# A hybrid encoder layer with routed experts: the second side's first gate and up weights, fetched before or after the routing

## The chip, the cores and the metric

The kernel runs on 1 core of one Trainium2 chip. The metric is the device time of one execution in microseconds. The core has five engines (TensorE, VectorE, ScalarE, GpSimd and SyncE), each with an instruction stream of its own, and 16 DMA engines, which work off transfers that the streams issue.

## The reference, cut to what matters

One layer of an encoder runs over 1024 prompt tokens and 8 sequences of 16 sample tokens, 1152 tokens in all, of width 1024. Four recurrent mixers come first; then a mixture of 16 experts of width 512, of which each token takes two; then a norm. All is fp32. The change touches the experts alone:

```python
scores = jax.nn.sigmoid(h.astype(f32) @ router_w.astype(f32))
sel = (scores + router_bias.astype(f32)).reshape(T, N_EXPERT_GROUPS, EXPERTS_PER_GROUP)
grp_score = jnp.sum(lax.top_k(sel, TOP_K)[0], axis=-1)
g_idx = jnp.argmax(grp_score, axis=-1)
in_grp = jnp.take_along_axis(sel, g_idx[:, None, None], axis=1)[:, 0]
expert = g_idx[:, None] * EXPERTS_PER_GROUP + lax.top_k(in_grp, TOP_K)[1]
...
return (jax.nn.silu(xb @ w_gate[e]) * (xb @ w_up[e])) @ w_down[e]
```

Which expert a block of tokens gets depends on the data: the assignments are sorted by expert, and each expert's share is padded to whole blocks (of 32 in the kernel).

## The kernel before

The mixers fill the first 1840 us. Then TensorE works through the output projection in three slices of tokens (512, 512 and 128), and behind each slice come the norm, the router's logits and the turning of the normed activations into rows, a chunk of 128 tokens after the other. These rows are what the experts gather from later, by token, so they go to HBM first (`h_rows`):

- TensorE transposes half a chunk (`half_rows`, L1696), ScalarE copies it to one of two buffers (`act_half`, L2194: `htok[c % 2]`), and SyncE stores each whole chunk (L1125). A buffer can be filled again only when the store of the chunk two before has landed (`m_hst`, L2192). Chunks 4 to 8 come at the end, back to back.
- Behind the last chunk TensorE counts tokens by expert (L1742 and on), and VectorE turns the counts into positions, step by step with TensorE. It signals SyncE and GpSimd by a count on `m_route`: `ROUTE_E0` when the experts of the blocks are known (`eint`, L3065), `ROUTE_IDX` when the gather's indices are (L3104).
- The padded blocks are 88 of 32 tokens. They are worked in 44 steps (`NST`) of two blocks, one on each "side": side 1 takes blocks 0 to 43, side 2 blocks 44 to 87. Each side has a weight buffer (`wset[0]`, `wset[1]`) of 12288 columns: gate at 0, up at 4096, down at 8192. Each third is fetched as two pieces of 1 MB.
- A step takes the gate and up matmuls of both sides (L1804, 128 of them, in four quarters, each of which waits for its piece), then the down matmuls of the step before (L1788). A step's pieces are fetched again only where the expert of that side is another one (`cond`, L1176 and L1182), each as soon as TensorE has used the piece before.

All fetches and stores of SyncE named here go, in its program's order, through SyncE's own queue. The order there, around the change:

- `h_rows` stores of chunks 0 to 3; after chunk 3 the gate and up pieces of expert 0 to side 1 (L1131), ahead of the routing, since block 0 nearly always has expert 0; stores of chunks 4 to 8; the store of the gate rows (L1133).
- Wait for `ROUTE_E0`; read the two first experts; fetch side 2's gate and up pieces of its first expert (L1146). Then for each of the four pieces wait until both sides have landed, and fetch side 1's again if its expert isn't 0 (L1151).
- Fetch side 1's down pieces (L1155, after a wait for `m_ht`); wait for `ROUTE_IDX`; fetch side 2's down pieces (L1159); fetch the gate vector to all partitions (L1162, 512 KB); wait for `ROUTE_TAB`; then the loop over the steps.

GpSimd gathers 128 rows for two steps at a time (L2460) from `ROUTE_IDX` on; TensorE turns them (L1773) and ScalarE copies them (L2244) before the first gate matmul.

Of the kernel before, what the change touches and what calls it, by code (L numbers as in the profile page):

```python
# [9 lines left out]
ALU = mybir.AluOpType  # L10
# [6 lines left out]
KD = D // P  # L17
# [7 lines left out]
NE = 16  # L25
BLK = 32
NGB = ((2 * T + NE * (BLK - 1)) // BLK + 3) // 4
NST = 2 * NGB
NB = 2 * NST
EPS = 1e-6  # L30
Q5 = 8
# [9 lines left out]
def _cst(name, n):  # L41
    CST[name] = (sum(v[1] for v in CST.values()), n)
# [3 lines left out]
_cst("neg_prompt", P); _cst("neg_sample", P); _cst("last", P); _cst("row", NSEQ); _cst("tri", 16)  # L46
_cst("token", NT); _cst("block", NB); _cst("before", NE)
NCST = sum(v[1] for v in CST.values())
# [193 lines left out]
def build(nc, A):  # L242

    with ExitStack() as ctx:
        def sb(name, shape):
            return ctx.enter_context(nc.sbuf_tensor(name, shape, F32))

        def sem(name):
            return ctx.enter_context(nc.semaphore(name))
# [5 lines left out]
        cond = sb("cond", [P, 72])  # L255
# [15 lines left out]
        def cut(start, n):  # L271
            assert start + n <= ARENA
            return arena[:, start:start + n]
# [12 lines left out]
        def bank(b, n=512, w=1):  # L286
            return psum[:, 512 * b:512 * b + n]
# [61 lines left out]
        e_wg, e_wu, e_wd = [[sem("e_w%s%d" % (w, i)) for i in range(2)] for w in "gud"]; e_x = [sem("e_x%d" % i) for i in range(2)]  # L349
# [174 lines left out]
        dsti = small[:, 72 + 2 * NGB:72 + 3 * NGB].bitcast(INT)  # L524
        erow = hist[0:1, 170:170 + 2 * NB].rearrange("p (a j) -> p a j", j=NB)
        eint = hist[0:1, 352:352 + 2 * NB].bitcast(INT).rearrange("p (a j) -> p a j", j=NB)
        at_j = cut(G0 + 144 * 8, 18 * NGB).rearrange("p (q j) -> p q j", j=NGB)
        fold_j, ids = hist[:, 530:530 + NGB], cut(G0 + 144 * 8 + 18 * NGB, P)
        at_r = cut(19456, 18 * P).rearrange("p (q r) -> p q r", r=P)
        assert G0 + 144 * 8 + 18 * NGB + P <= 31232 + 12288 and 352 + 2 * NB <= 530 and NGB <= 32  # L530

        WSET = 31232
        wset = [cut(0, 12288), cut(WSET, 12288)]
# [460 lines left out]
        def _(sp):  # L994
# [55 lines left out]
            for u in range(UNIT[("gate2", 0, 1)], UNIT[("xc", 0, 0)]):  # L1050
# [11 lines left out]
                if u in state_load:  # L1062
                    i = state_load[u]
# [43 lines left out]
            for b, (e, p, h) in enumerate(BLOCKS):  # L1107
# [6 lines left out]
                if b % 4 == 3:  # L1114
                    i = b % 8 // 4
# [7 lines left out]
            for c, t0 in enumerate(CHUNK_AT):  # L1123
                sp.wait_ge(m_htok, 2 * c + 2)
                sp.dma_start(h_rows[t0:t0 + P, :], htok[c % 2]).then_inc(m_hst[c % 2], 16)  # L1125
                if c == 3:
                    sp.wait_ge(o_fill, 3 * KD)
                    for at, done in ((0, e_wg), (4096, e_wu)):
                        for q in range(2):
                            a = at + 2048 * q  # L1130
                            sp.dma_start(wset[0][:, a:a + 2048], A["moe"][0][:, a:a + 2048]).then_inc(done[q], 16)  # L1131
            sp.wait_ge(m_htok, 2 * NT + 1)
            sp.dma_start(gate_rows, gate_t).then_inc(m_grow, 16)  # L1133
            sp.wait_ge(m_route, ROUTE_E0)

            def part_expert(j, i):

                e = sp.value_load(eint[:, 0, NST * i + j:NST * i + j + 1], min_val=0, max_val=NE - 1)
                return A["moe"][bass.ds(e, 1)].rearrange("a p c -> (a p) c")

            first = [part_expert(0, i) for i in range(2)]
            e0 = sp.value_load(eint[:, 0, 0:1], min_val=0, max_val=NE - 1)
            for at, done in ((0, e_wg), (4096, e_wu)):
                for q in range(2):
                    a = at + 2048 * q
                    sp.dma_start(wset[1][:, a:a + 2048], first[1][:, a:a + 2048]).then_inc(done[q], 16)  # L1146
            for at, done in ((0, e_wg), (4096, e_wu)):
                for q in range(2):
                    a = at + 2048 * q
                    sp.wait_ge(done[q], 32)  # L1150
                    sp.dma_start(wset[0][:, a:a + 2048], first[0][:, a:a + 2048], cond=(e0 > 0)).then_inc(done[q], 16)  # L1151
            sp.wait_ge(m_ht, 2 * NT)
            for q in range(2):
                a = 8192 + 2048 * q
                sp.dma_start(wset[0][:, a:a + 2048], first[0][:, a:a + 2048]).then_inc(e_wd[q], 16)  # L1155
            sp.wait_ge(m_route, ROUTE_IDX)
            for q in range(2):
                a = 8192 + 2048 * q
# [6 lines left out]
            now = None  # L1165
            for j in range(NST + 1):
                then = None
                if j + 1 < NST:
                    then = ([part_expert(j + 1, i) for i in range(2)],
                            [sp.value_load(eint[:, 1, NST * i + j + 1:NST * i + j + 2], min_val=0, max_val=1) for i in range(2)])  # L1170
                    for at, used, done in ((0, e_g, e_wg), (4096, e_u, e_wu)):
                        for q in range(2):
                            sp.wait_ge(used, 2 * j + q + 1)
                            for i in range(2):
                                a = at + 2048 * q
                                sp.dma_start(wset[i][:, a:a + 2048], then[0][i][:, a:a + 2048], cond=(then[1][i] > 0)).then_inc(done[q], 16)  # L1176
                if 1 <= j < NST:
                    for q in range(2):
                        sp.wait_ge(e_d, 2 * (j - 1) + q + 1)
                        for i in range(2):  # L1180
                            a = 8192 + 2048 * q
# [14 lines left out]
        def _(pe):  # L1196
# [19 lines left out]
            for n in range(3):  # L1216
                for j in range(3):
                    c = 3 * n + j
# [67 lines left out]
            for c in range(NT):  # L1286
# [46 lines left out]
                for lv, steps in enumerate(STEPS[c], 1):  # L1333
                    n, at = STAGE0[c] + lv - 1, STEP0[c][lv - 1]
# [249 lines left out]
            for i in range(4):  # L1584
# [34 lines left out]
                for q in range(4):  # L1619
                    j = 4 * i + q  # L1620
# [124 lines left out]
            for c in range(NT):  # L1745
# [6 lines left out]
            pe.wait_ge(m_route, ROUTE_POS)  # L1752
            nc.tensor.matmul(bank(7)[0:1, 256:256 + NB], ones[0:16, 0:1], cmpB[0:16, 0:NB],
                             start=True, stop=True).then_inc(m_turn, 1)
# [13 lines left out]
            def turn_block(j):  # L1768
                pe.wait_ge(e_x[j % 2], 16 * (j // 2 + 1))
                if j:  # L1770
                    pe.wait_ge(e_xc, j)
                for k in range(KD):
                    last = nc.tensor.transpose(bank(2 + k // 4)[:, P * (k % 4):P * (k % 4 + 1)],  # L1773
                                               xg[j % 2][:, k * P:(k + 1) * P], ident)
                last.then_inc(e_xt, 1)
# [18 lines left out]
            for j in range(NST):  # L1794
                pe.wait_ge(e_xc, j // 2 + 1)
                x = xT[j // 2 % 2]
                for w, ready, s in ((0, e_wg, e_g), (1, e_wu, e_u)):
                    for q in range(2):
                        pe.wait_ge(ready[q], 32 * (j + 1) + 16)
                        for k in range(4 * q, 4 * q + 4):  # L1800
                            for i in range(2):
                                for h in range(2):
                                    o, a = 64 * i + 32 * h, P * k + 64 * i + 32 * (j % 2)
                                    last = nc.tensor.matmul(bank(w)[o:o + 32, 0:256], x[:, a:a + 32],  # L1804
                                                            wset[i][:, 4096 * w + 512 * k + 256 * h:4096 * w + 512 * k + 256 * (h + 1)],
                                                            start=(k == 0), stop=(k == KD - 1))
                        last.then_inc(s, 1)
                if j % 2 and j + 1 < NST:
                    turn_block((j + 1) // 2)
                if j:  # L1810
                    down_step(j - 1)
                pe.wait_ge(e_hid, j + 1)
                for k in range(2):
                    last = nc.tensor.transpose(bank(4)[:, k * P:(k + 1) * P], ehid[:, k * P:(k + 1) * P], ident)
                last.then_inc(e_ht, 1)
# [663 lines left out]
        def _(dve):  # L2479
            V = Steps(dve, s_dve)  # L2480
            tt, ts, stt = nc.vector.tensor_tensor, nc.vector.tensor_scalar, nc.vector.scalar_tensor_tensor
# [16 lines left out]
            for n in range(3):  # L2498
                a = slice(n * N3, (n + 1) * N3)
# [83 lines left out]
            for c in range(NT):  # L2583
# [27 lines left out]
                for h in range(GH):  # L2611
                    a = slice(h * P, (h + 1) * P)
# [222 lines left out]
            for m in range(4):  # L2835
                a, b, r = l_aa[m % 2], l_i[m % 2], l_r[m % 2]
                first = slice(NP_TOK, T, SLEN)
# [221 lines left out]
            V.then(tt(ecol[:, 2:3], bank(7)[0:16, 200:201], ecol[:, 1:2], ALU.add))  # L3059
            V.then(ts(cmpB[0:16, 0:NB], c_("block", 0, NB)[0:16], ecol[:, 2:3], None, ALU.is_ge), m_route)  # L3060
            V.then(ts(nblk, hd(tot_to, NE)[:, :, NT - 1], 1.0 / BLK, (BLK - 1.0) / BLK - 0.498, ALU.mult, ALU.add))
            V.then(ts(nblk, nblk, ROUND, None, ALU.add))
            dve.wait_ge(m_turn, TURN_POST)
            V.then(ts(erow[:, 0, :], bank(7)[0:1, 256:256 + NB], NE - 1.0, None, ALU.min))
            V.then(nc.vector.tensor_copy(eint[:, 0, :], erow[:, 0, :]), m_route)  # L3065
            V.then(ts(nblk, nblk, ROUND, None, ALU.subtract))
            V.then(nc.vector.tensor_tensor_scan(nblk_to, ones[:, 0:NE], nblk, 0.0, ALU.mult, ALU.add))
# [69 lines left out]
            for s in range(NT + 2):  # L3137
                if s < NT:
                    c = CHUNKS[s]
# [7 lines left out]
                if 1 <= s < NT + 1:  # L3147
                    i = s - 1
# [9 lines left out]
                if s >= 2:  # L3158
                    i = s - 2
# [153 lines left out]
```

## Time and profile before

| what | us |
|---|---|
| median of 3 runs | 2526.44 |
| lowest and highest | 2526.21, 2530.12 |
| profiled execution, device time | 2521.97 |
| its span | 2520.2 |
| TensorE busy in the span | 2355.8 (93%) |
| VectorE, ScalarE, GpSimd busy | 1279.7, 817.3, 897.3 |

Mean granted TensorE clock of the profiled execution: 0.984. In the chain that ended last TensorE has 73% of the span, DMA 9%, VectorE 9%, ScalarE 4%. Times in the trace are microseconds from the start of the span. A chain is read downwards: each row is what the next one had to wait for.

### The profile page before, as it was taken

The numbers are of one execution on the slowest core, as the hardware profiler recorded it, in microseconds if no ns is written. First come the engines' busy times: TensorE is split into PE (matmuls) and PEld (weight loads), VectorE is DVE, ScalarE is ACT, GpSimd is POOL, SyncE is SP. The second block draws the span as 40 slices with busy tenths as digits, with TensorE's granted clock in tenths as the row PEclk, the third lists the DMA queues.
The fourth block names the chain that finished last, engine by engine and source line by source line (L and its number), as shares of the span: only waits on it lengthen the run. The fifth ranks groups of instructions, "written<-read, shape, count | busy, mean of one in ns | idle before, by whom it ended". The sixth has DMA issues, their size and how long they took to land.

```text
span 2520.2 us, 42314 instructions
## 1 busy us (share of the span) xinstructions
PE 2355.8 (93%) x16568; PEld 1600.9 (64%) x16568; DVE 1279.7 (51%) x2068; ACT 817.3 (32%) x1598; POOL 897.3 (36%) x816
## 2 busy tenths in 40 slices
PE   5999999999999999999899999999987999889994
PEld 3555787777777777776677767775464444434443
DVE  5337566666336566785959936895352101101115
ACT  3132223232222233325378732221142222222224
POOL 0001443443666556765945446661000000000003
PEclk9999999999999999999999999999988999999997
DMA  8231111112212212421201234433037556866436
GB/s 334 86 148 67 46 55 51 53 56 88 91 50 74 67 46 82 162 88 34 90 29 39 91 131 158 142 126 126 1 143 279 192 204 256 323 234 268 149 134 234
DMA packets 83402, 316.84 MB, mean 126 GB/s; under 512 B 10428, under 2 KB 37636, under 8 KB 59396
## 3 DMA queue, kind: packets, MB, share of 16 engines
q1 hardware_dynamic: 71108, 280.57, 30.4%
q0 software_dynamic: 8928, 22.03, 2.5%
q10 hardware_dynamic: 3168, 11.54, 1.1%
q8 instruction: 132, 2.16, 0.3%
q14 instruction: 66, 0.54, 0.1%
HBM read 711.76 MB, written 63.71 MB: 308 GB/s over the span
## 4 chain that ended last, share of the span: by engine, by line
PE 73%; DMA 9%; DVE 9%; ACT 4%; issue 3%; POOL 2%; SPq 1%; DVEq 0%; ACTq 0%; POOLq 0%
PE psum L836 24%; PE psum L1804 9%; PE psum L724 9%; PE psum L612 8%; DMA arena<-in_moe 7%; PE psum L1659 5%; PE psum L1788 4%; PE psum L1386 2%; ACT arena L2134 1%; PE psum L1274 1%; PE psum L636 1%; PE psum L1773 1%; PE psum L1248 1%; DMA arena<-in_qkv 1%; PE psum L1601 1%
## 5 line engine op out<-in xcount | busy, mean ns | idle before, releaser
L836 PE MATMUL psum<-arena 128*128 128x288 f32 x3360 | 863.2, 410 | 19.8 <-POOL arena L2320 6.6
L836 PEld LDWEIGHTS psum<-arena 128*128 128x128 f32 x3360 | 623.1, 191 | 202.0 <-issue 20.0
L1804 PE MATMUL psum<-arena 128*32 128x256 f32 x5632 | 323.2, 385 | 32.0 <-DMA arena<-in_moe 30.8
L1804 PEld LDWEIGHTS psum<-arena 128*32 128x32 f32 x5632 | 177.8, 111 | 163.8 <-DMA arena<-in_moe 38.2
L724 PE MATMUL psum<-arena 128*128 128x288 f32 x896 | 217.4, 406 | 0.0
L612 PE MATMUL psum<-arena 128*128 128x384 f32 x624 | 206.0, 489 | 2.9 <-issue 2.9
L724 PEld LDWEIGHTS psum<-arena 128*128 128x128 f32 x896 | 170.2, 190 | 47.2
L2450 POOL DMA_INDIRECT y_raw<-arena,small x22 | 23.5, 1068 | 486.0 <-PE psum L1773 414.6
L2333 POOL TENSOR_TENSOR arena<-arena,cst 128x288 f32<-128x288 f32 (+1 forms) x204 | 180.2, 886 | 29.9 <-ACT arena L930 9.7
L2253 ACT ACTIVATE arena<-psum 32x512 f32<-32x512 f32 x174 | 102.4, 589 | 227.5 <-PE psum L1788 226.0
L612 PEld LDWEIGHTS psum<-arena 128*128 128x128 f32 x624 | 117.1, 190 | 88.3 <-issue 10.4
L1788 PE MATMUL psum<-arena 128*32 128x512 f32 x1408 | 160.5, 594 | 9.8 <-DMA arena<-in_moe 9.2
L924 ACT ACTIVATE cst<-psum 128x288 f32<-128x288 f32 x192 | 78.8, 412 | 252.3 <-PE psum L836 232.9
L3130 DVE TENSOR_TENSOR arena<-arena,psum 128x256 f32<-128x256 f32 x44 | 18.5, 421 | 276.8 <-PE psum L1804 188.7
L930 ACT ACTIVATE arena<-psum 128x288 f32<-128x288 f32 (+2 forms) x186 | 74.2, 403 | 214.1 <-PE psum L836 213.5
L1659 PE MATMUL psum<-arena 128*128 128x512 f32 (+1 forms) x384 | 126.0, 487 | 0.3 <-issue 0.3
L2366 POOL TENSOR_TENSOR cst<-arena,cst 128x288 f32<-128x288 f32 x48 | 43.4, 903 | 189.2 <-ACT cst L924 188.8
L686 DVE SCALAR_TENSOR_TENSOR arena<-arena,vec 128x1024 f32<-128x1024 f32 x72 | 106.8, 1483 | 2.5
L1788 PEld LDWEIGHTS psum<-arena 128*32 128x32 f32 x1408 | 43.0, 110 | 98.3 <-issue 86.0
L1659 PEld LDWEIGHTS psum<-arena 128*128 128x128 f32 x384 | 63.1, 191 | 60.7 <-issue 60.4
L2460 POOL DMA_INDIRECT arena<-h_rows,hist x22 | 21.4, 973 | 207.3 <-DVE hist L3107 171.5
L3124 DVE TENSOR_TENSOR arena<-arena 128x1024 f32<-128x1024 f32 x22 | 27.0, 1225 | 123.5 <-ACT arena L2253 123.4
(610 smaller groups left out, 3406.0 us busy)
## 6 DMA issues: line engine op xcount, KB each, us to landing
arena<-in_moe SPq DMA_DIRECT2D x532, 1024.0 KB
arena<-in_gate SPq DMA_DIRECT2D x28, 1024.0 KB, 5.3
arena<-in_ada SPq DMA_DIRECT2D x12, 2048.0 KB, 9.7
gate_raw<-arena SPq DMA_DIRECT2D x128, 144.0 KB, 1.8
arena<-gate_raw SPq DMA_DIRECT2D x32, 576.0 KB, 4.0
y_rows<-arena ACTq DMA_DIRECT2D x22, 512.0 KB
arena<-in_br SPq DMA_DIRECT2D x8, 1024.0 KB, 6.9
y_save<-arena SPq DMA_DIRECT2D x3, 2304.0 KB, 9.2
```

What stands on the lines that cost most here:

```text
L612: last = nc.tensor.matmul(pset(s)[:, n, :], w[:, kk, :], src[:, kk, n * N3:(n + 1) * N3], start=(kk == 0), stop=(kk == K - 1))
L686: nc.vector.scalar_tensor_tensor(out=dst[:, 0:NP_TOK], in0=a, scalar=w, in1=dst[:, 0:NP_TOK], op0=ALU.mult, op1=ALU.add)
L724: last = nc.tensor.matmul(block_bank(b, i), w[:, k, :], x[:, k, :], start=(k == 0), stop=(k == 1))
L836: last = nc.tensor.matmul(bank(6 + i % 2)[:, 0:NQ4], w[:, k, :], x[:, k, :], start=(k == 0), stop=(k == 3))
L924: nc.scalar.activation(partial(u)[{1: 0, 2: 1, 4: 2, 5: 0}[j]], src, ACT.Copy).then_inc(u_ev, 1)
L930: last = nc.scalar.activation(dst, x, ACT.Copy)
L1386: last = nc.tensor.matmul(bank(1 + f)[:, hs[e]], cPS[:, hs[h]], gX[h] if i else gXT[h], start=True, stop=True)
L1659: last = nc.tensor.matmul(bank(u % 4)[:, 0:w], wo[m // 4][:, m % 4, k, :], merged[:, k, t0:t0 + w], start=(k == 0), stop=(k == KD - 1))
L1788: last = nc.tensor.matmul(bank(6 + j % 2)[o:o + 32], ehT[:, a:a + 32], wset[i][:, 8192 + 1024 * k + 512 * h:8192 + 1024 * k + 512 * (h + 1 ...
L1804: last = nc.tensor.matmul(bank(w)[o:o + 32, 0:256], x[:, a:a + 32], wset[i][:, 4096 * w + 512 * k + 256 * h:4096 * w + 512 * k + 256 * (h ...
L2253: last = nc.scalar.activation(yr[s % 2][64 * i + 32 * b:64 * i + 32 * b + 32, 512 * h:512 * (h + 1)], bank(6 + b)[64 * i + 32 * h:64 * i + ...
L2333: last = add(dst, dst, part, ALU.add)
```

## The change

A constant `MID = NE // 2 = 8` is added. Right behind the `h_rows` store of chunk 4, SyncE waits for the scaled last slice (`o_mul`) and the router's scores (`m_sc`) and fetches the gate and up pieces of expert 8 to side 2. VectorE writes a flag, whether side 2's first expert isn't 8, ahead of `ROUTE_E0`. Behind `ROUTE_E0`, where side 2's pieces were fetched, both sides now have a fetch on a condition: side 2 if the flag says that it isn't expert 8, side 1 if its expert isn't 0. The waits of TensorE on the pieces are counted up by 16, since both sides now have two counted fetches ahead of step 0.

```diff
+MID = NE // 2
...
                             sp.dma_start(wset[0][:, a:a + 2048], A["moe"][0][:, a:a + 2048]).then_inc(done[q], 16)
+                if c == 4:
+                    sp.wait_ge(o_mul, 3 * KD)
+                    sp.wait_ge(m_sc, 1)
+                    for at, done in ((0, e_wg), (4096, e_wu)):
+                        for q in range(2):
+                            a = at + 2048 * q
+                            sp.dma_start(wset[1][:, a:a + 2048], A["moe"][MID][:, a:a + 2048]).then_inc(done[q], 16)
...
             first = [part_expert(0, i) for i in range(2)]
-            e0 = sp.value_load(eint[:, 0, 0:1], min_val=0, max_val=NE - 1)
-            for at, done in ((0, e_wg), (4096, e_wu)):
-                for q in range(2):
-                    a = at + 2048 * q
-                    sp.dma_start(wset[1][:, a:a + 2048], first[1][:, a:a + 2048]).then_inc(done[q], 16)
-            for at, done in ((0, e_wg), (4096, e_wu)):
-                for q in range(2):
-                    a = at + 2048 * q
-                    sp.wait_ge(done[q], 32)
-                    sp.dma_start(wset[0][:, a:a + 2048], first[0][:, a:a + 2048], cond=(e0 > 0)).then_inc(done[q], 16)
+            other = [sp.value_load(eint[:, 0, 0:1], min_val=0, max_val=NE - 1),
+                     sp.value_load(eint[:, 1, 0:1], min_val=0, max_val=1)]
+            for i in (1, 0):
+                for at, done in ((0, e_wg), (4096, e_wu)):
+                    for q in range(2):
+                        a = at + 2048 * q
+                        sp.wait_ge(done[q], 32)
+                        sp.dma_start(wset[i][:, a:a + 2048], first[i][:, a:a + 2048], cond=(other[i] > 0)).then_inc(done[q], 16)
...
-                        pe.wait_ge(ready[q], 32 * (j + 1) + 16)
+                        pe.wait_ge(ready[q], 32 * (j + 2))
...
             V.then(ts(erow[:, 0, :], bank(7)[0:1, 256:256 + NB], NE - 1.0, None, ALU.min))
+            V.then(ts(eint[:, 1, 0:1], bank(7)[0:1, 256 + NST:257 + NST], float(MID), None, ALU.not_equal))
             V.then(nc.vector.tensor_copy(eint[:, 0, :], erow[:, 0, :]), m_route)
```

## Rows read from the trace of the kernel before

**Rows 1.** The chain that ended last, 1863 to 1975 us: start, length, what.

```profile
1875.02 3.17 DMA h_rows<-arena
...
1879.38 2.63 DMA h_rows<-arena
...
1883.05 0.49 PE psum L1742 x2
...
1902.69 5.03 DMA arena<-h_rows,hist
...
1910.84 9.20 PE psum L1804 x128
1920.65 12.15 DMA arena<-in_moe
1932.85 1.93 PE psum L1804 x32
```

**Rows 2.** SyncE's issues in order of time: start, first to last issue, line.

```profile
1859.99 1.97 SPq L1131 DMA_DIRECT2D arena<-in_moe  x4
1875.02 8.51 SPq L1125 DMA_DIRECT2D h_rows<-arena  x5
...
1889.89 2.09 SPq L1146 DMA_DIRECT2D arena<-in_moe  x4
1895.06 9.03 SPq L1151 DMA_DIRECT2D arena<-in_moe  x4
1904.29 0.88 SPq L1155 DMA_DIRECT2D arena<-in_moe  x2
1905.36 1.32 SPq L1159 DMA_DIRECT2D arena<-in_moe  x2
1906.73 1.01 SPq L1162 DMA_DIRECT2D arena<-gate_rows  x1
1914.84 20.66 SPq L1176 DMA_DIRECT2D arena<-in_moe  x16
```

**Rows 3.** ScalarE in order of time, 1855 to 1912 us; in brackets the idle time before.

```profile
1873.70 0.18 ACT L2227 ACTIVATE arena<-psum 128x16 f32<-128x16 f32 x1
...
1878.27 1.09 ACT L2194 ACTIVATE arena<-psum 128x512 f32<-128x512 f32 x2 [1.93 <-DMA h_rows<-arena]
...
1882.10 1.09 ACT L2194 ACTIVATE arena<-psum 128x512 f32<-128x512 f32 x2 [1.40 <-DMA h_rows<-arena]
```

**Rows 4.** Busy time by stretch: us, PE, PEld, DVE, ACT, POOL, clock, DMA share, GB/s.

```profile
1892.00:1901.00 9.00, 6.28 (x68) 4.17 (x65) 8.28 (x24) 4.85 (x9) 0.00 (x0) 1.00 1.00 421
1901.00:1904.00 3.00, 1.87 (x14) 1.40 (x14) 2.05 (x12) 1.68 (x3) 1.12 (x1) 1.00 0.17 71
...
1908.00:1914.00 6.00, 4.89 (x40) 2.88 (x43) 0.00 (x0) 2.31 (x2) 0.94 (x1) 0.50 1.00 397
```

**Rows 5.** Line L1125 between 1874 and 1884 us: its five stores' landing.

```profile
DMA to landing us min/median/max: 2.6/2.7/3.2
```

**Rows 6.** Line L949, a store of 144 KB on SyncE: one about 1040, one issued at 1053.43 us.

```profile
DMA to landing us min/median/max: 1.8/1.8/1.8
...
DMA to landing us min/median/max: 8.1/8.1/8.1
```

**Rows 7.** The issue just ahead of it on SyncE, and its size and landing.

```profile
1049.39 0.43 SPq L1058 DMA_DIRECT2D rows<-in_lru_w  x1
...
rows<-in_lru_w SPq DMA_DIRECT2D x1, 512.0 KB, 11.7
```

**Rows 8.** The gathers of line L2460: the first, the second, all 22: landing.

```profile
DMA to landing us min/median/max: 5.0/5.0/5.0
...
DMA to landing us min/median/max: 10.3/10.3/10.3
...
DMA to landing us min/median/max: 4.2/6.7/12.8
```

**Rows 9.** VectorE, 1855 to 1912 us: one of its chain of small steps.

```profile
1887.79 0.17 DVE L3066 TENSOR_SCALAR cst<-cst 128x16 f32<-128x16 f32 x1
```

## The prediction

> **What bounds the kernel now.** TensorE bounds the span as a whole, but the change lies in the one stretch where it doesn't, the passage from the output projection to the experts. I read the chain that ended last over that passage [rows 1], then the issues of SyncE in order of time [rows 2]. The chain goes through the stores of chunks 4 and 6 of `h_rows` (1875.02, and 1879.38 to about 1882.0), the counting on TensorE (from 1883.05), VectorE's positions, the first gather (1902.69, 5.03 us), step 0's gate and up matmuls (1910.84 to 1920.04), and then a wait for step 1's weights, which ends at 1932.80. No link of it is the fetch that the change moves forward. That fetch (L1146) is issued from 1889.89 on, and the waits behind it are over when the last issue of L1151 has gone, at 1895.06 + 9.03 = 1904.1 [rows 2]. The matmuls that need it start 6.7 us later, since their activations come later. So the fetch is hidden already, with 6.7 us to spare, and asking for it earlier takes nothing off the chain directly. Two things remain to be costed: what it does to the queue where it lands, and what its absence does to the queue that it leaves.
>
> **Is the guess right?** Counting the assignments with the reference on its own inputs (its default seed) gives experts 0 to 8 these blocks of 32: 4, 6, 5, 4, 4, 5, 6, 5, 6. The first eight take 39, so expert 8 has blocks 39 to 44, and side 2 begins at block 44. The first expert is 8, for one step, and 9 from step 1 on. The guess holds; the second fetch should be skipped.
>
> **Part 1, the fetch behind the store of chunk 4.** Its own wait is free: the scores were written by 1873.88 [rows 3], before the store of chunk 4 at 1875.02 [rows 2]. It then puts 4.19 MB ahead of the stores of chunks 5 to 8. ScalarE can't fill a buffer again until the store two chunks before has landed, and it waits for that already: 1.93 us ahead of chunk 6 and 1.40 us ahead of chunk 8 [rows 3]. These stores land 2.6 to 3.2 us after their issue [rows 5], with nothing ahead of them.
>
> What do they take behind a large transfer? The nearest rows are two equal stores of 144 KB in the same queue. One with nothing ahead landed in 1.8 us. The other, issued at 1053.43, took 8.1 us and landed at 1061.5 [rows 6]; the load issued ahead of it at 1049.39 landed after 11.7 us, at 1061.1 [rows 7]. So a store of SyncE doesn't pass what it issued before.
>
> The four pieces take, from first issue to last landing, no more than from 1889.89 to 1904.09 less about 0.6 for the sequencer's last steps: 13.6 us [rows 2]. Their bytes alone take 4.19 MB by 421 GB/s = 10.0 us [rows 4]. Issued at 1875.02 + 0.35, they have landed at 1889.0. Chunk 5's store, issued behind them, and chunk 6's each add 0.52 MB by 421 GB/s = 1.25 us, so chunk 6's lands at 1891.5. Before, ScalarE took up chunk 8 at 1882.10 [rows 3] after a landing at 1882.0. That is **+9.4 us** on the chain at this point. Bounds: with the bytes alone behind chunk 4's store (lands 1878.2, +10.0, +2.5 = 1890.7, less some overlap of its landing) +8.0; with a straggling DMA engine +10.5. Nothing else uses the time: TensorE's count of experts stands in its program behind the last of these transposes, VectorE waits for that count, SyncE and GpSimd for VectorE. In particular the experts' flags, the gather, and step 0 all move by the whole of it.
>
> **Part 2, the flag.** One more small VectorE operation ahead of `ROUTE_E0`, in a chain without gaps: 0.17 us and its hand-over [rows 9], **+0.2 us**. SyncE reads one more value and issues eight skipped fetches in place of four true and four skipped ones; each skipped one takes a few tenths of a us, and this is over long before `ROUTE_IDX`, behind which the gather goes out at 1902.69 [rows 1], 12.8 us after the first issue of L1146 [rows 2], so it costs nothing. TensorE's changed wait costs nothing.
>
> **Part 3, what the old place is spared.** Side 1's down pieces (L1155) stood behind the waits of L1151, to 1904.1. Now they go out 3 to 5 us after `ROUTE_E0` and have landed before `ROUTE_IDX`. Side 2's (L1159) still wait for `ROUTE_IDX`, and now they are issued at once with it; before, they went out at 1905.36, behind L1155 [rows 2]. The first gather waits for the same signal, so 2.1 MB now compete with it. The first gather took 5.0 us, its rows moving while the DMA engines had room (share 0.17 in 1901 to 1904 [rows 4]); the second, wholly beside weights (share 1.00), 10.3; the median of 22 is 6.7 [rows 8]. Ends: 0 and +5.3. I take the median, since only 2 MB stand beside it instead of 4 and more: **+1.8 us**. The Trainium skill, "DMA: Bandwidth & Descriptors", section "Queues, rings and completion order", says that a DMA engine alternates between its queues packet by packet. By that rule, with the packet counts for both, the gather would get a third of the bytes and the price would be 2.5 us; no row here shows the split for this gather.
>
> So step 0 starts 9.4 + 0.2 + 1.8 = 11.4 us later, at 1922.2.
>
> Step 1 gets some of it back. Its pieces (side 2 changes to expert 9) were asked for from 1915.3 on (1914.84 [rows 2] is the issue for side 1, skipped; side 2's I put 0.4 us behind it), when the down pieces and the gate vector (4.7 MB, issued from 1904.29 to 1906.73 [rows 2]) were still in the queue ahead of them; the DMA engines were full (share 1.00, 397 GB/s in 1908 to 1914 [rows 4]) and the last piece landed at 1932.8 [rows 1], 17.5 us after the first was asked for. Now half of that load is gone long before and the rest finishes at about 1920, while the first piece of step 1 is asked for at 1915.3 + 11.4 = 1926.7. With a free queue the four need 13.6 us, as above: 1940.3. The last quarter of step 1 (1.93 us) starts 1940.3 - 1932.8 = **7.5 us** later than before. The give-back is 11.4 - 7.5 = 3.9 us. From there on every step has the same pieces and the same waits, shifted.
>
> **Sum.** +7.5 us. Against the profiled execution's own numbers: span 2520.2 to 2527.7, device time 2521.97 to 2529.5. The median of the runs lies 4.5 us above the profiled one; I add the difference to the median: 2526.44 + 7.5 = **2533.9 us**. With the ends of the terms: least 8.0 + 0.2 + 0 - 3.9 = +4.3; most 10.5 + 0.2 + 5.3 - 3.9 = +12.1.
>
> **Rivals.**
> First, on the other side, not slower: the stores are not held up, because stores and loads move side by side on the DMA engines and the small one lands early. It decides at the landing of chunk 5's store: if that lands by 1880, as the stores of [rows 5] would, ScalarE loses nothing. Then the chain moves by 0.2 + 1.8 = 2.0 us, step 1's pieces are asked for at 1917.3 with a queue that has emptied, land at 1930.9 instead of 1932.8, and the time is 1.9 us less: 2524.5. For it speaks that HBM writes and reads are different directions; against it [rows 6] and [rows 7], where a store and a load of the same queue show it straight. Where the store is held up for half of the fetch, +3 to +5 comes out. The Trainium skill ("DMA: Bandwidth & Descriptors", "Queues, rings and completion order") says that completion is not in the order of issue for one issuing engine; by it, such an early landing could be. The 8.1 us row speaks against it for this kind of store. Chance 0.15 for both forms together.
>
> Second, the guess misses, because the order of equal scores or the rounding makes block 44 another expert's. Then the second fetch goes out some 2.5 us after `ROUTE_E0`, the down pieces stand behind it as before, and there is no give-back: 9.4 + 0.2 and 0.6 for the extra read: +10.2, 2536.6. Step 1 shows one changed side in the trace (it waits), which fits 8 then 9, but also others. Chance 0.03.
>
> Third, TensorE's granted clock. It was 0.50 in 1908 to 1914 [rows 4], after the idle time ahead of the gather, and step 0 took 9.20 us where four quarters at the 1.93 us of step 1's last make 7.7 [rows 1]. With 11 us more of idleness ahead, step 0 and the turning could run at the low level (1.2 GHz) throughout. A quarter at 2.4 GHz takes 1.93 us [rows 1], so step 0 is at most 4 by 3.9 = 15 us, of which only its first quarter and part of the others delay the asking for step 1: +3 us more, +10.5, 2536.9. The opposite is as possible: the low stretch can fall into the new idle time and be over at step 0, -1 us. Chance of the slow form 0.12.
>
> **How the numbers follow.** Forecast 0.70; not held up or half 0.15; miss 0.03; low clock 0.12. About 0.2% (5.05 us) is what a measurement of this kernel can tell from no change. Of the forecast's 0.70, with ends +4.3 and +12.1 and the runs' own spread of 4 us, I put 0.55 beyond +5.05 and 0.15 within. Slower: 0.55 + 0.03 + 0.12 = 0.70. The first rival is within 0.2% in nearly all its forms: same 0.15 + 0.11 = 0.26, faster 0.04. Range: from 2526, which leaves out most of the first rival's early landing, to 2540 (the most of the terms, +12.1, and a little of the clock): 2526 to 2540.
>
> **What would show it.** In the profile of the changed kernel: ScalarE (L2194) waits about 9 to 11 us for `h_rows` ahead of chunk 7 or 8, and the count L1742 starts near 1892.5 instead of 1883.05. The landings of L1125 in that stretch have a maximum over 10 us. SyncE's two issues of L1155 come before the gather. The first gather takes 6 to 8 us. Step 1's wait for `in_moe` ends about 18 us after step 0 starts instead of 22, and all steps behind it are shifted by the same 7 to 8 us. The prediction is wrong if L1125's landings stay at 3 us (first rival), if four more 1 MB fetches appear behind `ROUTE_E0` (second), or if later steps take back more than 4 us.

## The result, and the profile after

The changed kernel takes 2537.14 us (median of 9 runs, 2533.68 to 2541.18) against 2526.44 us (9 runs, 2523.10 to 2530.54). The ratio is 1.0040 (95% interval 1.0031 to 1.0049), which is +10.1 us (7.8 to 12.4): slower, by more than the 0.2% that can be told from no change. The forecast was +7.5 us with a range of 2526 to 2540.

The profiled execution has a span of 2536.0 us against 2520.2. Its first 1870 us contain nothing of the change and are up to 3.4 us off the ones of before, so all that follows is measured from the store of chunk 4, the last point that both kernels reach in the same way: 1875.02 before [rows 1], 1876.50 after.

The chain that ended last, changed kernel, 1863 to 1995 us (start, length, what; "SPq" is SyncE issuing a transfer, `in_moe` the experts' weights; L1126 is the store of the rows, L1139 the new fetch, L1748 the count, L1810 the gate and up matmuls); it answers to [rows 1]:

```profile
1876.50 0.33 SPq L1126
...
1878.85 0.71 SPq L1139
1879.60 12.99 DMA h_rows<-arena
...
1895.56 0.48 PE psum L1748 x2
...
1915.41 8.49 DMA arena<-h_rows,hist
...
1927.03 9.90 PE psum L1810 x128
1937.55 8.24 DMA arena<-in_moe
1945.83 1.93 PE psum L1810 x32
```

Chunk 5's store is issued right behind the fetch, at 1879.60, and takes 12.99 us to land, where the stores of [rows 5] took 2.6 to 3.2. ScalarE shows the wait as idle time (in brackets), which answers to [rows 3]. The first row is chunk 6, which waits for chunk 4's store as before; the second is chunk 7, which waits for chunk 5's:

```profile
1880.00 1.09 ACT L2200 ACTIVATE arena<-psum 128x512 f32<-128x512 f32 x2 [2.18 <-DMA h_rows<-arena]
1892.67 1.09 ACT L2200 ACTIVATE arena<-psum 128x512 f32<-128x512 f32 x2 [11.59 <-DMA h_rows<-arena]
```

SyncE's issues in order of time, changed kernel, which answer to [rows 2]:

```profile
1903.29 3.03 SPq L1157 DMA_DIRECT2D arena<-in_moe  x8
1906.52 0.90 SPq L1161 DMA_DIRECT2D arena<-in_moe  x2
1914.69 0.85 SPq L1165 DMA_DIRECT2D arena<-in_moe  x2
```

Eight fetches on a condition go through in 3.03 us (L1157), side 1's down pieces follow at 1906.52 (L1161), and side 2's stand until 1914.69 (L1165), 0.7 us ahead of the gather. The busy time by stretch says whether the eight moved anything (us, PE, PEld, DVE, ACT, POOL, clock, DMA share, GB/s; the stretches are answers to [rows 4]):

```profile
1887.00:1892.00 5.00, 0.00 (x0) 0.00 (x0) 0.00 (x0) 0.00 (x0) 0.00 (x0) 0.50 0.98 325
1892.00:1897.00 5.00, 3.67 (x31) 3.16 (x31) 0.37 (x1) 2.44 (x5) 0.00 (x0) 0.50 0.46 189
...
1902.00:1907.00 5.00, 4.84 (x31) 2.99 (x29) 4.42 (x18) 4.42 (x8) 0.00 (x0) 1.00 0.01 2
```

From 1902 to 1907 the DMA engines have a share of 0.01: the second fetch is skipped, the guess of expert 8 holds. From 1887 to 1892 no compute engine has anything to do while the DMA engines have 0.98: that idle time is the price of the change.

### The profile page after: what moved, and what is told of

Read it like the earlier page. It is cut to its first block, busy times and chain, and to the rows that moved or that the text cites. A ratio compares the mean times of both kernels' runs of the same rounds, so it can differ in the third digit from the quotient of the medians.

```text
span 2536.0 us, 42323 instructions
## 1 busy us (share of the span) xinstructions
PE 2359.2 (93%) x16568; PEld 1600.0 (63%) x16568; DVE 1279.7 (50%) x2069; ACT 817.0 (32%) x1598; POOL 895.5 (35%) x816
## 4 chain that ended last, share of the span: by engine, by line
PE 72%; DMA 9%; DVE 9%; ACT 4%; issue 3%; POOL 2%; SPq 1%; DVEq 0%; ACTq 0%; POOLq 0%
PE psum L837 24%; PE psum L1810 9%; PE psum L725 9%; PE psum L613 8%; DMA arena<-in_moe 7%; PE psum L1665 4%; PE psum L1794 4%; PE psum L1392 2%; ACT arena L2140 1%; PE psum L1280 1%; PE psum L637 1%; PE psum L1779 1%; PE psum L1254 1%; POOL arena L2339 1%; DMA arena<-in_qkv 1%
## 5 line engine op out<-in xcount | busy, mean ns | idle before, releaser
L837 PE MATMUL psum<-arena 128*128 128x288 f32 x3360 | 863.7, 410 | 19.3 <-ACT cst L925 6.8
L837 PEld LDWEIGHTS psum<-arena 128*128 128x128 f32 x3360 | 623.1, 191 | 201.9 <-issue 19.5
L1810 PE MATMUL psum<-arena 128*32 128x256 f32 x5632 | 325.1, 386 | 29.0 <-DMA arena<-in_moe 27.9
L1810 PEld LDWEIGHTS psum<-arena 128*32 128x32 f32 x5632 | 178.2, 111 | 161.6 <-DMA arena<-in_moe 39.0
L3137 DVE TENSOR_TENSOR arena<-arena,psum 128x256 f32<-128x256 f32 x44 | 18.5, 421 | 279.2 <-PE psum L1810 190.7
```

Of the source, the lines that this page charges most:

```text
L837: last = nc.tensor.matmul(bank(6 + i % 2)[:, 0:NQ4], w[:, k, :], x[:, k, :], start=(k == 0), stop=(k == 3))
```

## The experiments

Since runs of the same kernel differ by several us, each verdict rests on both the timed ratio and the passage in the trace. Five numbers are read off the chain of each kernel: the count of experts (L1742 of before) from chunk 4's store; the first gather; the start of step 0 from chunk 4's store; from there to the start of step 1's last quarter; and their sum. "Ratio" is that to the kernel before, with its interval.

| kernel | count | gather | step 0 | to step 1's last quarter | sum | ratio |
|---|---|---|---|---|---|---|
| before | 8.0 | 5.0 | 35.8 | 22.0 | 57.8 | 1 |
| before, profiled again | 7.9 | 4.8 | 34.7 | 21.7 | 56.3 | |
| changed | 19.1 | 8.5 | 50.5 | 18.8 | 69.3 | 1.0040 (1.0031 to 1.0049) |
| fetch behind the last store | 8.1 | 8.8 | 39.0 | 18.6 | 57.6 | 1.0004 (0.9992 to 1.0016) |
| half behind chunk 4, half behind the last | 16.0 | 8.6 | 47.6 | 18.5 | 66.1 | 1.0023 (1.0014 to 1.0032) |
| GpSimd's queue | 14.0 | 8.4 | 45.4 | 18.7 | 64.0 | 1.0011 (1.0001 to 1.0022) |
| changed, down pieces held | 19.3 | 4.5 | 46.7 | 19.5 | 66.2 | 1.0026 (1.0014 to 1.0038) |
| behind the last store, held | 7.9 | 5.2 | 36.0 | 19.3 | 55.4 | 0.9996 (0.9986 to 1.0006) |
| wrong guess | 20.9 | 8.9 | 51.9 | 18.7 | 70.6 | 1.0064 (1.0043 to 1.0084) |
| behind chunk 6 | 8.7 | 10.6 | 41.7 | 19.1 | 60.8 | 1.0007 (0.9997 to 1.0017) |
| behind chunk 6, held | 8.4 | 4.5 | 35.8 | 19.3 | 55.1 | 0.9991 (0.9975 to 1.0006) |
| the same again | 8.6 | 4.5 | 36.1 | 20.2 | 56.3 | 0.9988 (0.9978 to 0.9998) |

All edits are to the changed kernel. Up to the count, "changed, down pieces held" and "wrong guess" do the same as the changed kernel, and so they repeat its main number: 19.3 and 20.9 us beside 19.1.

**The fetch behind the last store.**

```diff
-                if c == 4:
-                    sp.wait_ge(o_mul, 3 * KD)
...
             sp.dma_start(gate_rows, gate_t).then_inc(m_grow, 16)
+            sp.wait_ge(o_mul, 3 * KD)
+            sp.wait_ge(m_sc, 1)
+            for at, done in ((0, e_wg), (4096, e_wu)):
+                for q in range(2):
+                    a = at + 2048 * q
+                    sp.dma_start(wset[1][:, a:a + 2048], A["moe"][MID][:, a:a + 2048]).then_inc(done[q], 16)
```

> The guessed fetch (expert 8, side 2, gate and up) moves from behind the store of chunk 4 to behind the last store of the rows and of the gate rows; all else is the changed kernel. Theory (stores stand in SyncE's queue behind the fetch): the stores land after 2.6 to 3.2 us again, the count of experts starts 8.0 us after chunk 4's store as before, not 19.1. What is left against the kernel before: 0.2 us for the flag, and a first gather of 7 to 8.5 us beside side 2's down pieces instead of 5.0, partly given back at step 1 (its last quarter starts about 18.8 us after step 0, not 22.0). Sum 0 to +1 us against before, about 10 us below the changed kernel. Rival (the loss comes from something else in the changed kernel: the flag, the doubled waits of SyncE, the lower clock): at least half of the 10 us stays, +5 us or more against before.

The chain of this kernel (L1747 is the count, L1809 the gate and up matmuls):

```profile
1876.99 3.23 DMA h_rows<-arena
...
1881.41 2.61 DMA h_rows<-arena
...
1885.07 0.49 PE psum L1747 x2
...
1904.06 8.80 DMA arena<-h_rows,hist
...
1915.98 10.09 PE psum L1809 x128
1926.68 7.83 DMA arena<-in_moe
1934.55 1.93 PE psum L1809 x32
```

The stores land in 3.23 and 2.61 us, the count is back at 8.1 us, and the time is 1.0004 of before. Everything else of the change is still in: the flag, the conditions, the early down pieces. So the place of the fetch among the stores is what costs, and the rival (half of the loss stays) is out. The slow gather (8.8 us) and the shorter way to step 1 (18.6 us) are there too and nearly cancel each other: +3.8 and -3.4 us.

**Half of it.**

```diff
                 if c == 4:
...
-                    for at, done in ((0, e_wg), (4096, e_wu)):
+                    for at, done in ((0, e_wg),):
...
             sp.dma_start(gate_rows, gate_t).then_inc(m_grow, 16)
+            for at, done in ((4096, e_wu),):
+                for q in range(2):
+                    a = at + 2048 * q
+                    sp.dma_start(wset[1][:, a:a + 2048], A["moe"][MID][:, a:a + 2048]).then_inc(done[q], 16)
```

> Two of the four pieces (gate) stay behind chunk 4's store, the two up pieces go behind the last store. Theory: chunk 5's store stands behind 2.1 MB instead of 4.2 MB, so it lands after about 8 us instead of 13.0 (each piece of 1 MB takes about 2.5 us), and the count starts about 14 us after chunk 4's store, 5 us sooner than in the changed kernel. Time about +5 us against before. Rival (a fixed cost of any fetch at that place, such as a drained queue or the low clock after an idle TensorE): the count stays within 1 to 2 us of 19.1 and the time at +8 to +10 us.

The chain (L1752 is the count), and under it the DMA share by stretch:

```profile
1878.88 11.34 DMA h_rows<-arena
...
1893.18 0.48 PE psum L1752 x2
```

```profile
1884.00:1888.00 4.00, 0.00 (x0) 0.00 (x0) 0.47 (x2) 0.00 (x0) 0.00 (x0) 0.50 0.96 328
1888.00:1891.00 3.00, 0.05 (x1) 0.05 (x1) 0.00 (x0) 0.70 (x2) 0.00 (x0) 0.50 0.28 115
```

Between the two theories. Half of the bytes takes the ratio from 1.0040 to 1.0023, as expected, but the count moved only 3.1 us forward, not 5: chunk 5's store landed after 11.3 us, not 8. It landed at 1890.22. From 1888 to 1891 the DMA engines had a share of only 0.28; asked for by half a microsecond, it is 1.01 from 1888.0, 0.41 from 1888.5, and 0.06 from 1889.0 until the landing. 0.06 is one engine of 16. So the bulk was through by 1888.9, and the store landed 1.3 us later, when all but one engine had stopped. That accounts for 1.3 of the 3.3 us by which it was later than expected; in the rest the two pieces and the stores moved below the 421 GB/s of [rows 4] (328 GB/s from 1884 to 1888). Why one engine was late, and why the rate was lower, isn't shown.

**The same pieces in GpSimd's queue.** They have a semaphore of their own, `g_guess`; SyncE waits for it ahead of the conditions, and the counts of the other waits are lowered by 16.

```diff
-                if c == 4:
...
-                        sp.wait_ge(done[q], 32)
+                        sp.wait_ge(done[q], 16)
+                        sp.wait_ge(g_guess, 64)
...
+            pool.wait_ge(o_mul, 3 * KD)
+            pool.wait_ge(m_sc, 1)
+            pool.wait_ge(m_htok, 10)
+            for at, done in ((0, e_wg), (4096, e_wu)):
+                for q in range(2):
+                    a = at + 2048 * q
+                    pool.dma_start(wset[1][:, a:a + 2048], A["moe"][MID][:, a:a + 2048]).then_inc(g_guess, 16)
```

> The same four pieces at the same moment, but issued by GpSimd in its own queue (with a semaphore of their own, which SyncE waits for), so that the row stores have SyncE's queue for themselves. Theory (order within SyncE's queue is the cause, not the DMA engines' bandwidth): stores and fetch share the DMA engines, a store of 0.5 MB takes 4 to 6 us instead of 13, the count starts 11 to 13 us after chunk 4's store, the time is +3 to +5 us against before. Rival (the engines' bandwidth is what the stores lack, whatever the queue): stores land after 10 us and more, the count at 17 us or more, the time as in the changed kernel.

The stores' landing, and the chain (L1742 is the count, L1804 the gate and up matmuls):

```profile
DMA to landing us min/median/max: 3.4/7.7/8.3
```

```profile
1875.17 3.36 DMA h_rows<-arena
...
1879.72 8.31 DMA h_rows<-arena
...
1889.20 0.48 PE psum L1742 x2
```

Same bytes, nearly the same moment, other queue: the four stores beside the fetch take 6.0 to 8.3 us, where the two behind it in the changed kernel took 12.7 and 13.0, and the count comes at 14.0 instead of 19.1. Both theories have a part. Of the 11.0 us that the count lost, 5.0 go when the fetch leaves the stores' queue; the other 6.0 us stay. That they stay because stores and fetch share the 16 DMA engines fits the rows (share 1.01, 416 GB/s from 1880 to 1886), but no run separates it from what else differs between the two queues. I had put this price at 3 to 5 us. The forecast's first rival had said that a store beside the fetch would cost nothing; with a queue of its own it costs 6 us. The Trainium skill ("DMA: Bandwidth & Descriptors", "Issuing engines are not separate DMA queues") says that transfers from all issuing engines run on the same 16 DMA engines; the 6.0 to 8.3 us agree. The section's next sentence, that issuing from several engines only saves a sequencer's issue time, doesn't hold for this kernel: the ratio fell from 1.0040 to 1.0011.

**Side 2's down pieces held.**

```diff
             sp.wait_ge(m_route, ROUTE_IDX)
+            sp.wait_ge(e_x[0], 16)
```

> The changed kernel with one wait more: SyncE holds side 2's down pieces until the first gather has landed. Theory (the first gather took 8.5 us instead of 5.0 since 2.1 MB of down weights now go out with it): the gather takes 5.0 to 5.5 us again, step 0 starts 3 us sooner; the down pieces and the gate vector then are 5 us later and still in front of step 1's pieces, which costs 0 to 2 us of it. Time 1 to 3 us below the changed kernel. Rival (the gather is slower for another reason, such as rows just stored): it still takes 8 us and the time doesn't fall.

```profile
1916.43 4.50 DMA arena<-h_rows,hist
...
1924.06 8.50 PE psum L1811 x128
1933.17 10.34 DMA arena<-in_moe
1943.55 1.93 PE psum L1811 x32
```

The first gather takes 4.50 us instead of 8.49, and step 0 starts at 46.7 instead of 50.5. To step 1's last quarter it is 19.5 instead of 18.8, so 0.7 us go back. In sum 3.1 us, and the ratio falls from 1.0040 to 1.0026, though the two intervals overlap. The gather's price was what went out beside it: side 2's down pieces, and the gate vector, which stands behind them in SyncE's program and so is held too.

**Both: behind the last store, and held.** The diffs of the first and of the fourth kernel of the experiments together.

> The guessed fetch behind the last store, and side 2's down pieces held until the first gather has landed. Theory: the two costs of the change are separate and both go: count 7.9 us after chunk 4's store, first gather 4.5 to 6 us instead of 8.8, step 0 at about +36 after chunk 4's store, step 1's end at +56 to +57 against +59.4 before. Time -2 to -3 us against the kernel before. Rival (the 1 to 3 us that step 1 gets back came only from the down pieces being early, which holding them undoes): step 1's end at +59, time as before.

Chunk 4's store, the gather and step 1's last quarter in its chain:

```profile
1877.27 2.99 DMA h_rows<-arena
...
1904.95 5.24 DMA arena<-h_rows,hist
...
1932.63 1.93 PE psum L1810 x32
```

Count 7.9, gather 5.2, step 0 at 36.0, and the sum 55.4, which is 1.7 us less than the mean of the two traces of before (57.1). The ratio, 0.9996 (0.9986 to 1.0006), can't tell that from nothing. The costs are separate, as the theory had it; the gain of 2 to 3 us that it gave isn't shown by the runs.

**A wrong guess.**

```diff
-MID = NE // 2
+MID = NE // 2 + 1
```

> The changed kernel with the guess set to expert 9, which block 44 doesn't have: the flag fires and the four pieces of expert 8 are fetched a second time behind the choice. Theory: the rows' stores are held up as in the changed kernel (count at +19); in addition 4.2 MB go out some 2.5 us after the experts are known and the down pieces behind them, so the first gather takes about 10 us and step 1's pieces stand in the queue again (last quarter 22 us after step 0's start, not 18.8). Time +14 to +16 us against before. Rival (a miss costs only the bytes and is hidden): time as the changed kernel, +10.

SyncE's issues, and the DMA share behind them:

```profile
1905.64 4.13 SPq L1157 DMA_DIRECT2D arena<-in_moe  x8
...
1933.75 0.75 SPq L1182 DMA_DIRECT2D arena<-in_moe  x2
```

```profile
1910.00:1920.00 10.00, 4.64 (x58) 3.46 (x58) 7.71 (x26) 2.77 (x6) 1.94 (x2) 1.00 1.01 423
1920.00:1927.00 7.00, 0.33 (x2) 0.33 (x3) 0.00 (x0) 0.00 (x0) 0.12 (x1) 0.53 1.00 414
```

The pieces do move a second time: 423 GB/s for 10 us and 414 for 7 more are 7.1 MB, where the down pieces, the gate vector and two gathers together have 5.8. The passage is only 1.3 us longer than with the right guess, and that comes from the count (20.9 instead of 19.1), ahead of the second fetch. There chunk 5's store landed 17.9 us after chunk 4's was issued, again with one DMA engine of 16 at work (0.06) for its last 0.8 us. From the count on, the way to step 1's last quarter is 49.7 us, with the right guess 50.3. The gather took 8.9 us and the way to step 1 18.7, not the 10 and 22 expected: the queue was full to 1927, but step 1's pieces (L1182) were asked for from 1933.75 on, when it had emptied. Yet the timed ratio is 1.0064 (1.0043 to 1.0084) against 1.0040 (1.0031 to 1.0049), higher by 6 us. The intervals overlap, with 4 runs here. Whether a miss costs anything stays open; in this trace the second fetch costs nothing up to step 1.

**Behind chunk 6.**

```diff
-                if c == 4:
+                if c == 6:
```

> The guessed fetch behind the store of chunk 6 instead of chunk 4. The stores of chunks 7 and 8 then stand behind 4.2 MB and land 12 to 13 us after their issue. Theory (what costs is that ScalarE waits for a buffer, and only the stores of chunks 4 to 6 free one that is used again): no cost at the count, +7.9 us after chunk 4's store although two stores land late; the gather can't start before they have landed, which is 5 us earlier than it does. Time 0 us against before, within 1 us of the fetch behind the last store. Rival (late stores as such cost, by the gather or by TensorE's order): count at +10 or more, or the gather later than 20 us after the count; time +3 us and more.

The landing of the five stores, and the chain (L1748 is the count):

```profile
DMA to landing us min/median/max: 2.9/3.5/13.7
```

```profile
1881.77 2.93 DMA h_rows<-arena
...
1885.74 0.49 PE psum L1748 x2
...
1905.11 10.57 DMA arena<-h_rows,hist
```

Stores that land late (13.7 us at most) cost the count almost nothing: 8.7 instead of 8.0. A late store costs where its buffer is needed again; the ones of chunks 7 and 8 free none. The expected time of 0 us holds within the interval (1.0007, 0.9997 to 1.0017), but the trace has the passage 3.0 to 4.5 us longer than before, and what makes it so is the gather, 10.57 us. I had expected that to be as with the fetch behind the last store (8.80); it was the slowest of all. Why isn't shown.

**Behind chunk 6, and held, timed twice.**

> The same with side 2's down pieces held until the first gather has landed. Theory: as with the fetch behind the last store and the pieces held, perhaps 0.5 us better, since side 1's down pieces are through before the gather: gather 4.5 to 5 us, step 1's end at +56 after chunk 4's store, time -3 us against before. Rival: as for the other held form, step 1's end at +59.

> The fetch behind chunk 6's store and side 2's down pieces held, timed once more, since the passage is 2.7 us shorter there than before and the first interval (0.9975 to 1.0006) includes no change. Theory: passage 56.5 to 57 us again, ratio 0.9985 to 0.9995. Rival (nothing is left of it at the end): ratio 1.000 or more.

The chain of the first of the two (L1749 is the count, L1811 the gate and up matmuls):

```profile
1885.77 0.48 PE psum L1749 x2
...
1905.61 4.45 DMA arena<-h_rows,hist
...
1913.19 8.96 PE psum L1811 x128
1922.77 9.67 DMA arena<-in_moe
1932.48 1.93 PE psum L1811 x32
```

The passage is 55.1 and 56.3 us, against 57.8 and 56.3 in the two traces of before. The ratios are 0.9991 and 0.9988 (0.9978 to 0.9998). Up to the end of step 1's last quarter, as the second expectation counts, the second trace has 58.2 us, not the 56.5 to 57 expected; its ratio is the one expected. This is the best version here: about 3 us below the kernel before at the second timing and 13 us below the changed one. That it is faster than the kernel before isn't firmly shown: one of the two intervals includes no change, and the second trace's passage is as long as that of before, profiled again.

**Before, profiled again.**

> The kernel before, profiled once more, to see how far the steps behind the passage differ from one execution to the next. In the changed kernel's trace the passage (chunk 4's store to step 1's end) is 11.5 us longer, and steps 2 to 43 another 2.5 us. Theory: the passage repeats within 1 us (59.4), the 42 steps behind it (523.1 us here) vary by 2 us and more with no change at all. Rival (the later steps do cost something in the changed kernel): they repeat within 0.5 us.

Its chain, and under it the last step's rows of both traces of before and of the changed kernel (the down matmuls of the last step):

```profile
1876.67 3.08 DMA h_rows<-arena
...
1884.60 0.49 PE psum L1742 x2
...
1903.40 4.81 DMA arena<-h_rows,hist
...
1911.34 8.84 PE psum L1804 x128
1920.79 12.17 DMA arena<-in_moe
1933.00 1.93 PE psum L1804 x32
```

```profile
2462.21 3.64 PE L1788 MATMUL psum<-arena 128*32 128x512 f32 x32 [0.52 <-DVE arena L3134]
```

```profile
2465.92 3.64 PE L1788 MATMUL psum<-arena 128*32 128x512 f32 x32 [0.52 <-DVE arena L3134]
```

```profile
2477.70 3.64 PE L1794 MATMUL psum<-arena 128*32 128x512 f32 x32 [0.52 <-DVE arena L3141]
```

From step 1's last quarter to the last step's down matmuls it is 2462.21 - 1932.85 = 529.4 and 2465.92 - 1933.00 = 532.9 us in the two traces of before, and 2477.70 - 1945.83 = 531.9 in the changed one. What looked like 2.5 us lost in the later steps lies between two executions of the same kernel. The passage itself repeats less well than expected: 57.8 and 56.3.

## Why the prediction came out as it did

**That the fetch was hidden already:** right. Moving it took nothing off the chain; with the fetch behind the last store, where it disturbs no store, the time is that of before (1.0004).

**That the guess holds:** right. The DMA engines are idle (0.01) where the second fetch would run.

**The stores behind the fetch, +9.4 us:** the right mechanism, undersized: the count moved from 8.03 to 19.06 us behind chunk 4's store, **+11.0 us**, beyond the upper bound of 10.5. Two steps of the term fell short. First, chunk 5's store landed 16.1 us after chunk 4's was issued, not the 15.2 of the forecast. The end of the fetch and the stores behind it moved at 325 GB/s (1887 to 1892) where the term had 421 [rows 4]; the held and the wrong-guess kernels have such a stretch too (329 GB/s from 1888 to 1893, 334 from 1888 to 1892). Why the rate is lower there isn't shown. The four issues took longer than those of L1146 (2.63 instead of 2.09 us, [rows 2]), but that doesn't decide the landing: in the held kernel they took 2.32 us and the store landed at 16.3, in the wrong-guess kernel 2.50 and 17.9. Second, I let the count follow the landing of chunk 6's store, which put it 2.2 us behind the landing of chunk 5's. What it followed was ScalarE's and TensorE's two chunks of work from chunk 5's landing on (1892.59 to 1895.56, 3.0 us), with TensorE granted 0.50 of its clock, its lower level, after the idle wait. The two steps are 0.9 and 0.8 us. A straggling DMA engine, for which the forecast had kept 1 us at its upper end, isn't among the causes here: up to the landing the share is 0.90 and more. The half and the wrong-guess kernels do show one, more than 1 us behind the others. And the GpSimd kernel shows that a queue of their own would have spared the stores only 5 of the 11 us.

**The flag, +0.2 us:** from the count to the gather 19.85 us instead of 19.64, but 18.80 in the second trace of before. In the time from the count to the gather it is lost between two executions of the same kernel. The operation itself is in the trace (L3071): 0.15 us, and 0.18 us from its start to that of VectorE's next one, as forecast.

**The gather, +1.8 us:** 8.49 instead of 5.03 us, **+3.5 us**, and the held kernel gives 4.50. The choice of the median of [rows 8] was too low; the value lay halfway between it (6.7) and the second gather (10.3), which stood beside weights as this one does, and in the kernel with the fetch behind chunk 6 the first gather took 10.57. The estimate from the Trainium skill ("DMA: Bandwidth & Descriptors", "Queues, rings and completion order"), by its alternation packet by packet, 2.5 us, was nearer, and also too low.

**The give-back at step 1, 3.9 us:** from step 0's start to step 1's last quarter 18.8 instead of 22.0 us, **3.2 us**; the forecast had 18.1. Step 0 itself was slower by 0.7 us (9.90 instead of 9.20), but its length doesn't set this way: behind the last store it took 10.09 us and the way 18.6, in GpSimd's queue 8.85 and 18.7. What the other 0.7 us are isn't shown.

**The sum:** by the trace 69.3 - 57.8 = +11.5 us at step 1 (+12.3 against the mean of two traces of before), forecast +7.5; by the runs +10.1 us (7.8 to 12.4). The forecast is just outside that interval: the count and the gather were taken too low and the give-back too high, and all three push the same way. 11.0 + 0.2 + 3.5 - 3.2 = 11.5. The count was beyond its own bound; that the time is within the stated range is owed to the room that the other terms' ends left, the gather's above all.

**The rivals:** the stores that aren't held up are out (12.99 us). The miss didn't happen; where it was made to happen, the way to step 1 was not 22 us again, against its reasoning. The low clock was there in part: step 0 took 9.90 us instead of 9.20, and the eight transposes ahead of the count 1.97 us, where eight took 1.14 at the full clock.

## What to carry to other kernels

Before a transfer is moved ahead of where it stands, ask which smaller ones will be issued behind it in the same queue, and which of those frees a buffer that is needed again: here the place behind chunk 4's store cost 11 us at the count, the one behind chunk 6's 0.7 us. A transfer that is hidden already takes nothing off the chain by coming earlier. It can only make room in the queue that it leaves (here about 3 us on the way to step 1), against its price where it lands. And when an early fetch empties a queue, look at what now starts at the same moment as the transfer on the chain: one more wait, on the gather's landing, was worth 3 to 6 us at step 0.

## What the runs showed that I had not expected

Stores in a queue of their own still took 7.7 us in the median beside a 4.2 MB fetch, 5 us more than alone. The end of a store can hang on one DMA engine of 16 for more than a microsecond. And a miss of the guess, 4.2 MB fetched twice, added nothing to the way from the count to step 1's last quarter (49.7 against 50.3 us), though the DMA engines were full from 1910 to 1927.
